# Rotary sum at the end of VectorE's slot, rotary tables scaled in pieces, and the root of the q/k norms as a power on GpSimd

**Profiler page.** One profiled execution on the slowest core, in us unless ns is written; L12 is line 12 of the kernel. 1 busy time (PEld: TensorE's weight loads), 2 busy tenths in 40 slices (PEclk: granted clock), 3 DMA queues, 4 the chain that ended last, 5 costly groups with the idle time before them and its releaser, 6 DMA issues.

```text
span 945.2 us, 15647 instructions; the slowest of 8 cores (935.3 to 945.2 us)
## 1 busy us (share of the span) xinstructions
PE 780.3 (83%) x5045; PEld 404.4 (43%) x5112; DVE 497.9 (53%) x900; ACT 302.7 (32%) x567; POOL 136.4 (14%) x146
## 2 busy tenths in 40 slices
PE   1366755565699999999978888868999999999998
PEld 1133322222344444444445555544444444444443
DVE  1367777777455555555537888873332223322333
ACT  3467533323222222222326656551111111112000
POOL 1522354544300000000000000000000000000000
PEclk9789999999799999999999999987999999999999
DMA  7456242900539122311230000042220223200694
GB/s 187 112 150 174 42 68 45 45 7 1 84 45 184 35 45 45 46 18 28 46 52 2 2 1 2 2 80 77 45 39 11 42 45 45 43 4 1 224 312 154
DMA packets 32655, 61.17 MB, mean 65 GB/s; under 512 B 12160, under 2 KB 13056, under 8 KB 32000
## 3 DMA queue, kind: packets, MB, share of 16 engines
q0 software_dynamic: 20304, 26.39, 20.3%
q1 hardware_dynamic: 12272, 33.79, 11.3%
HBM read 76.97 MB, written 13.51 MB: 96 GB/s over the span
## 4 chain that ended last, share of the span: by engine, by line
PE 61%; DVE 11%; issue 9%; POOL 8%; ACT 4%; DMA 4%; DVEq 1%; SPq 1%; ACTq 0%; POOLq 0%
PE p_pair L433 25%; PE p_pair L338 25%; POOL s_tS L819 7%; PE p_pair L446 6%; ACT s_PT L545 3%; DVE s_qn L607 3%; DVE s_onb L742 2%; DMA s_xbuf<-xin 2%; DMA s_stT<-state_t 2%; PE p_pair L412 1%; PE p_pair L403 1%; PE p_pair L365 1%; DVE s_xnb L572 1%; DVE s_rq L603 1%; PE p_pair L314 1%
## 5 line engine op out<-in xcount | busy, mean ns | idle before, releaser
L338 PE MATMUL p_pair<-s_xnT,s_ring 128*128 128x512 bf16 (+2 forms) x1256 | 236.2, 349 | 2.1 <-ACT s_qT L476 0.8
L338 PEld LDWEIGHTS p_pair<-s_xnT,s_ring 128*128 128x128 bf16 x1280 | 116.3, 99 | 121.8 <-issue 1.3
L433 PE MATMUL p_pair<-s_xnT,s_ring 128*128 128x512 bf16 (+1 forms) x616 | 130.0, 350 | 2.6 <-DVE s_qT L708 1.1
L314 PE MATMUL p_pair<-s_wqkv,s_xnT 128*128 128x512 bf16 x402 | 104.2, 401 | 6.8 <-DMA s_wqkv<-w_qkv 5.6
L433 PEld LDWEIGHTS p_pair<-s_xnT,s_ring 128*128 128x128 bf16 x640 | 58.9, 100 | 62.4 <-issue 3.0
L403 PE MATMUL p_pair<-s_xnT,s_wza 128*128 128x256 bf16 (+1 forms) x576 | 66.5, 271 | 20.3 <-DVE s_za L723 15.1
L300 PE MATMUL p_pair<-s_ident,s_qb 128*128 128x128 bf16 x172 | 18.8, 225 | 63.4 <-DVE s_qb L595 62.3
L757 DVE TENSOR_TENSOR s_m<-s_sgb,p_pair 128x512 f32<-128x512 f32 (+1 forms) x40 | 24.3, 608 | 87.9 <-PE p_pair L433 87.3
L545 ACT ACTIVATE s_PT<-p_pair 128x1024 bf16<-128x1024 f32 x66 | 64.1, 1021 | 17.4 <-PE p_pair L365 17.4
L819 POOL TENSOR_TENSOR s_tS<-s_qn,s_tabq 128x512 f32<-128x512 f32 x34 | 59.8, 1757 | 64.8 <-DVE s_qn L607 64.8
L433 PE MATMUL p_pair<-s_obT,s_ring 128*128 128x512 bf16 (+1 forms) x320 | 65.8, 349 | 0.0
(11 more groups left out here) (90 smaller groups left out, 878.0 us busy)
## 6 DMA issues: line engine op xcount, KB each, us to landing
s_xbuf<-xin SPq DMA_DIRECT2D x18, 512.0 KB, 6.5
s_xo<-xin SPq DMA_DIRECT2D x17, 512.0 KB, 6.5
y<-s_xo SPq DMA_DIRECT2D x34, 256.0 KB, 4.2
s_ring<-w_b POOLq DMA_DIRECT2D x32, 256.0 KB, 4.6
s_ring<-w_g POOLq DMA_DIRECT2D x32, 256.0 KB, 4.7
s_wqkv<-w_qkv POOLq DMA_DIRECT2D x6, 512.0 KB, 11.0
s_wza<-w_za POOLq DMA_DIRECT2D x8, 256.0 KB, 9.0
s_wo<-w_o POOLq DMA_DIRECT2D x2, 1024.0 KB, 11.5
```

What stands on the lines that cost most here:

```text
L314: ins = e.matmul(bank(n % 4), lhsT=xnT[:, k, ucol(u)], rhs=wqkv[w][:, k, :], start=(k == 0), stop=(k == 7))
L338: ins = e.matmul(o, lhsT=ring[ch % RING][:, k, :], rhs=xnT[:, k, c0:c0 + width], start=(k == 0), stop=(k == 7))
L433: ins = e.matmul(o, lhsT=ring[ch % RING][:, k, :], rhs=src[:, k, c0:c0 + w], start=(k == 0), stop=(k == 7))
```

**Starting point.**

| what | value |
|---|---|
| measured time, median of 3 | 948.69 us (947.61 to 950.45) |
| time of the profiled execution | 946.44 us |
| its span, slowest core | 945.2 us (8 cores: 935.3 to 945.2) |
| busy: TensorE, VectorE, ScalarE, GpSimd | 780.3, 497.9, 302.7, 136.4 us |
| sine product L819, GpSimd, 128x512 | 34 times, mean 1757 ns |
| chain of waits, 0 to 260 us: sine product L819 / norm product L607 / issue | 23.8% / 10.2% / 17.2% |

**Reference program.**

```python
xn = _rms_norm(h, norm_w)
p = jnp.einsum('ntd,de->nte', xn, w_in)
q, k, v, z_a, b, c, hc, z_b, g_a, g_b = jnp.split(p, _split_points(), axis=-1)
q = _rope(_rms_norm(q.reshape(n, t, N_HEADS, HEAD_DIM), q_norm_w), pos)      # 16 heads of 64
k = _rope(_rms_norm(k.reshape(n, t, N_KV_HEADS, HEAD_DIM), k_norm_w), pos)   # 4 heads of 64

def _rms_norm(x, w):
    r = lax.rsqrt(jnp.mean(x * x, axis=-1, keepdims=True) + EPS)
    return x * r * w
def _rope(x, pos):        # cos, sin of pos * inv
    return concatenate([x1 * cos - x2 * sin, x2 * cos + x1 * sin])
```

**Change tried.** The rotary sum of item t-3 moves from the first to the last place in VectorE's slot. The root on ScalarE and the reciprocal on VectorE go; in their place GpSimd makes, right behind the sine product of the item before, a multiply-add and a power of -0.5 on the 128x4 or 128x8 head sums. The key table is scaled in three pieces at the start, and the query table only at item 12. What is left out below are the new tile `mhalf`, 128x8, which holds -0.5, and the names of the new semaphores.

```diff
@@ -492,12 +493,6 @@
                             e.copy(out=vf[:], in_=bank(n % 4)[:, 256:512]).then_inc(s_vf, 1)
                         e.copy(out=V65[:, u, :, 0:64],
                                in_=bank(n % 4)[:, 256:512].rearrange("p (g d) -> p g d", d=64)).then_inc(s_v, 1)
-                    e.wait_ge(s_ssum, n + 1)
-                    if n >= 2:
-                        e.wait_ge(s_rinv, n - 1)
-                        e.wait_ge(s_qn, n - 1)
-                    e.activation(out=rq[n % 2][:, 0:nh], in_=ssq[n % 2][:, 0:nh], func=AF.Sqrt, bias=EPS,
-                                 scale=1.0 / 64).then_inc(s_rt, 1)
 
             e.wait_ge(d_const, 96)
             e.wait_ge(s_qtr, NQ)
...
@@ -575,6 +570,38 @@
             e.wait_ge(d_nw, 16)
             norm_x(0)
             for t in range(NQ + 4):
+                if 0 <= t - 2 < NQ:
+                    n = t - 2
+                    kind, u = QITEMS[n]
+                    nh, tab = (4, tabk) if kind == "kv" else (8, tabq)
+                    e.wait_ge(s_rt, n + 1)
+                    if kind == "kv":
+                        e.wait_ge(s_v, n + 1)
+                    if n >= 2:
+                        e.wait_ge(s_tS, n - 1)
+                    e.tensor_tensor(out=heads(qn[n % 2], nh), in0=heads(bank(n % 4), nh),
+                                    in1=rq[n % 2][:, 0:nh].unsqueeze(2).broadcast_to([128, nh, 64]),
+                                    op=ALU.mult).then_inc(s_qn, 1)
+                    e.wait_ge(s_qn, n + 1)
+                    if kind == "kv":
+                        e.wait_ge(s_tabk, 1 if n < 2 else (2 if u < 8 else 3))
+                    else:
+                        e.wait_ge(s_tabq, 1)
+                    if n >= 2:
+                        e.wait_ge(s_rope, n - 1)
+                    e.tensor_tensor(out=heads(tC[n % 2], nh), in0=heads(qn[n % 2], nh),
+                                    in1=tab[:, u, 0, :].unsqueeze(1).broadcast_to([128, nh, 64]),
+                                    op=ALU.mult).then_inc(s_tC, 1)
+                if t + 1 < NX:
+                    norm_x(t + 1)
+                if 0 <= t - 1 < NQ:
+                    n = t - 1
+                    nh = 4 if QITEMS[n][0] == "kv" else 8
+                    e.wait_ge(s_sq, n + 1)
+                    if n >= 2:
+                        e.wait_ge(s_rinv, n - 1)
+                    e.tensor_reduce(out=ssq[n % 2][:, 0:nh], in_=heads(sq[n % 2], nh), axis=AX.X,
+                                    op=ALU.add).then_inc(s_ssum, 1)
                 if 0 <= t - 3 < NQ:
                     n = t - 3
                     kind, u = QITEMS[n]
...
@@ -595,36 +622,6 @@
                         e.tensor_tensor(out=qb[n % 2][:, 0:nh * 64].rearrange("p (h t d) -> p h t d", t=2, d=32),
                                         in0=tC[n % 2][:, 0:nh * 64].rearrange("p (h t d) -> p h t d", t=2, d=32),
                                         in1=swapped(tS[n % 2], nh), op=ALU.add).then_inc(s_rope, 1)
-                if 0 <= t - 2 < NQ:
-                    n = t - 2
-                    kind, u = QITEMS[n]
-                    nh, tab = (4, tabk) if kind == "kv" else (8, tabq)
-                    e.wait_ge(s_rt, n + 1)
-                    e.reciprocal(out=rq[n % 2][:, 0:nh], in_=rq[n % 2][:, 0:nh]).then_inc(s_rinv, 1)
-                    e.wait_ge(s_rinv, n + 1)
-                    if n >= 2:
-                        e.wait_ge(s_tS, n - 1)
-                    e.tensor_tensor(out=heads(qn[n % 2], nh), in0=heads(bank(n % 4), nh),
-                                    in1=rq[n % 2][:, 0:nh].unsqueeze(2).broadcast_to([128, nh, 64]),
-                                    op=ALU.mult).then_inc(s_qn, 1)
-                    e.wait_ge(s_qn, n + 1)
-                    if n == 0:
-                        e.wait_ge(s_tabq, 2)
-                    if n >= 2:
-                        e.wait_ge(s_rope, n - 1)
-                    e.tensor_tensor(out=heads(tC[n % 2], nh), in0=heads(qn[n % 2], nh),
-                                    in1=tab[:, u, 0, :].unsqueeze(1).broadcast_to([128, nh, 64]),
-                                    op=ALU.mult).then_inc(s_tC, 1)
-                if t + 1 < NX:
-                    norm_x(t + 1)
-                if 0 <= t - 1 < NQ:
-                    n = t - 1
-                    nh = 4 if QITEMS[n][0] == "kv" else 8
-                    e.wait_ge(s_sq, n + 1)
-                    if n >= 2:
-                        e.wait_ge(s_rt, n - 1)
-                    e.tensor_reduce(out=ssq[n % 2][:, 0:nh], in_=heads(sq[n % 2], nh), axis=AX.X,
-                                    op=ALU.add).then_inc(s_ssum, 1)
 
             e.wait_ge(s_usin, 1)
             e.wait_ge(s_qtr, NQ)
...
@@ -784,23 +781,42 @@
                 for h in range(2):
                     e.dma_start(out=wqkv[i][:, 4 * h:4 * h + 4, :], in_=wq_d[i, :, 4 * h:4 * h + 4, :]).then_inc(d_wq[i], 16)
 
+            def root(n):
+
+                nh = 4 if QITEMS[n][0] == "kv" else 8
+                e.wait_ge(s_ssum, n + 1)
+                if n >= 2:
+                    e.wait_ge(s_qn, n - 1)
+                e.tensor_scalar(out=rq[n % 2][:, 0:nh], in0=ssq[n % 2][:, 0:nh], scalar1=1.0 / 64, scalar2=EPS,
+                                op0=ALU.mult, op1=ALU.add).then_inc(s_rinv, 1)
+                e.wait_ge(s_rinv, n + 1)
+                e.tensor_tensor(out=rq[n % 2][:, 0:nh], in0=rq[n % 2][:, 0:nh], in1=mhalf[:, 0:nh],
+                                op=ALU.pow).then_inc(s_rt, 1)
+
             e.dma_start(out=ident[:], in_=ident_d).then_inc(d_id, 16)
+            e.memset(mhalf[:], -0.5).then_inc(s_mh, 1)
+            e.wait_ge(s_mh, 1)
             load_wq(0)
             e.memset(V65[:, :, :, 64:65], 2.0)
             e.memset(V65c[:, :, :, 64:65], 2.0).then_inc(s_ones, 1)
             e.wait_ge(d_const, 96)
             e.wait_ge(d_tab, 16)
-            e.tensor_tensor(out=tabk[:].rearrange("p u c d -> p (u c) d"), in0=tabq[:].rearrange("p u c d -> p (u c) d"),
-                            in1=wkb[:].unsqueeze(1).broadcast_to([128, 2 * NU, 64]), op=ALU.mult).then_inc(s_tabq, 1)
-            e.wait_ge(s_tabq, 1)
-            e.tensor_tensor(out=tabq[:].rearrange("p u c d -> p (u c) d"), in0=tabq[:].rearrange("p u c d -> p (u c) d"),
-                            in1=wqb[:].unsqueeze(1).broadcast_to([128, 2 * NU, 64]), op=ALU.mult).then_inc(s_tabq, 1)
-            e.wait_ge(s_tabq, 2)
+            for i, (u0, u1) in enumerate(((SAMPLE, NU), (0, 8), (8, 16))):
+                e.tensor_tensor(out=tabk[:, u0:u1, :, :].rearrange("p u c d -> p (u c) d"),
+                                in0=tabq[:, u0:u1, :, :].rearrange("p u c d -> p (u c) d"),
+                                in1=wkb[:].unsqueeze(1).broadcast_to([128, 2 * (u1 - u0), 64]),
+                                op=ALU.mult).then_inc(s_tabk, 1)
+            root(0)
             for n in range(NQ):
                 kind, u = QITEMS[n]
                 nh, tab = (4, tabk) if kind == "kv" else (8, tabq)
                 if n == 2:
                     load_wq(1)
+                elif n == 12:
+                    e.wait_ge(s_tabk, 3)
+                    e.tensor_tensor(out=tabq[:].rearrange("p u c d -> p (u c) d"),
+                                    in0=tabq[:].rearrange("p u c d -> p (u c) d"),
+                                    in1=wqb[:].unsqueeze(1).broadcast_to([128, 2 * NU, 64]), op=ALU.mult).then_inc(s_tabq, 1)
                 elif n == 10:
                     load_wq(2)
                 elif 18 <= n < 18 + RING:
...
@@ -814,11 +830,17 @@
                     e.dma_start(out=masks[:], in_=masks_d).then_inc(d_mask, 16)
                     e.dma_start(out=cmask[:], in_=cmask_d).then_inc(d_mask, 16)
                 e.wait_ge(s_qn, n + 1)
+                if kind == "kv":
+                    e.wait_ge(s_tabk, 1 if n < 2 else (2 if u < 8 else 3))
+                else:
+                    e.wait_ge(s_tabq, 1)
                 if n >= 2:
                     e.wait_ge(s_rope, n - 1)
                 e.tensor_tensor(out=heads(tS[n % 2], nh), in0=heads(qn[n % 2], nh),
                                 in1=tab[:, u, 1, :].unsqueeze(1).broadcast_to([128, nh, 64]),
                                 op=ALU.mult).then_inc(s_tS, 1)
+                if n + 1 < NQ:
+                    root(n + 1)
             e.wait_ge(s_rope, NQ)
             e.wait_ge(s_qtr, NQ)
             e.wait_ge(d_kv[15], 32)
```

More of the change, by code:

```diff
@@ L126, in build_program @@
         den = [sb("den%d" % i, 109792 + 32 * i, [128, 8]) for i in range(2)]
+        mhalf = sb("mhalf", 109952, [128, 8])
         cpo = sb("cpo", 109856, [128, 8, 2])
@@ L190, in build_program @@
                                                         sem("k_f32"), sem("q_turned"), sem("q_evicted"))
-        s_tabq, s_ones, s_usin = sem("tables_done"), sem("ones_done"), sem("state_copied")
```

(1 more changed line is left out.)

**Effect.** New time over old: 1.0955, so slower.

The changed kernel takes 1040.5 us (median) against 949.11 us for the kernel before, measured beside it: ratio 1.0955, 95% interval 1.0926 to 1.0985. It is slower by 91.4 us, and above the forecast range.

A forecast was written before the change was run, and what follows sets the result against it. The prediction took a ring through rotary sum, projection and head sum to bound the query items: 4.75 us against 3.90, less 0.05 overlap. 34 items times 0.8 is 27 us; 948.7 + 27 = 976 us, range 958 to 998.

The forecast's parts named there:

- The ring: Query items: rotary sum, transposes, projection, square, head sum wait on each other in turn; 4.75 us an item, 0.85 over 3.90.
- The projection's term: Query items: the projection matmuls on TensorE, put at 1.89 us of the 4.75 us an item.
- the worst: Query items: TensorE idles longer, its clock falls, and a projection at the 1.2 GHz level adds up to 1.9 us each.
- The power on GpSimd: Query items: both root operations lie beside the projection's path, with about 1.9 us of room; the power had no measured row.
- GpSimd's own ring: Query items: sine product 1.77 us, norm product 0.69, hand-overs 0.4, plus the root operations on GpSimd.
- the case that the projection is not held by the rotary sum: Query items: only GpSimd's operations bind, about 3.45 us with a root of 0.6; kernel near 933 us; 0.07 for faster.
- The key/value items: Items ahead of the query stretch: should stay near their present pace.
- The query table's move: Scaling of 5.04 us leaves the start and returns at item 12, holding that item's sine product; counted as nothing.

**Why the prediction was wrong in size and right in kind.**

**Main cause: the rotary sum behind the head sum closes a ring through the projection, and the waits in that ring hold TensorE's clock at its 1.2 GHz level for most of the query stretch.** I had forecast 976 us, with a range of 958 to 998; it took 1040.5. With the rotary sum moved and nothing else changed, the kernel took 1025.7 us against 950.6, 75 of the 91 us that the whole change lost; with six more matmuls behind each projection, which keep TensorE busy and the clock at 1.00, that kernel took 975.5.

**The ring: right.** I had reasoned that with the rotary sum last in VectorE's slot, each projection waits for a rotary sum which waits for the head sum of the projection before, and had summed it to 4.75 us an item, 4.70 with overlap. With the sum moved and TensorE kept busy by six matmuls that nobody reads, an item took 4.59 us, the kernel 975.5. At full clock the ring is worth (4.59 - 3.91) x 33 = 22 us; I had 27. That this kernel's time meets my 976 is partly luck: in its trace the first query item was already 4.4 us late (114.15 for 109.72).

**The projection's term: mis-sized, the step that failed.** I put the projection at the 1.89 us that it took in the kernel before and left the low clock to the end of my range: I had named 1.9 us more for an item as the worst, which is 65 us over 34 items, but the range ended 22 us above the forecast. In the changed kernel eight projection matmuls took up to 3.62 us, the granted clock was 0.64 in the mean from 120 to 240 us (the 1.2 GHz level is 0.5), and an item took 6.12 us. With the sum moved alone it was 6.14 at a clock of 0.60, with the extra matmuls 4.59 at 1.00: the clock cost 1.55 us an item, 51 us, more than twice the ring itself. It was not an event now and then, as my range had it, but the state of most of the stretch: the ring puts a wait of 2.5 us into each item, where the kernel before had 1.75 at a clock of 0.99, and a slower projection lengthens the ring, which keeps the waits. The Trainium skill says in "TensorE: Matmul & The Clock Gate", section "What's actually happening", that "the default state is throttled, and activity releases the throttle". The granted clocks of 0.60 without the extra matmuls and 1.00 with them agree.

**The power on GpSimd: hidden in the query stretch, as I had said, but for another reason.** I had left 1.9 us for the two root operations before GpSimd's own ring would bind; the 0.6 us that I took for a root in the case that the projection is not held by the rotary sum had no row, and the traces show 2.0 to 2.35 us for a query item's two root operations. In the changed kernel with TensorE kept busy they took 0.52 and 1.64 us with 0.15 between, 2.31 together, and the step was 5.38 us instead of 4.59. So with the clock given back the changed kernel still took 1016.4 us in the traced run, above my range: there the root binds. They are hidden in the changed kernel only because the slow projections stretch the ring to 6.1 us: the step is the same with the power (6.12) and without it (6.14). With the rotary sum put back first, the change still lost 60 us (1010.6), at 5.36 us an item, bound by sine product, root operations and norm product in turn. Each half of the change loses by itself, 75 and 60 us, and the two don't add: together they lost 91.

**The key/value items: wrong.** I had left them at their pace; the first query head sum came 19.0 us later (128.73 for 109.72). Here the power is on the path, between head sum and norm product. The first timeline is of the kernel before, with ScalarE's root and VectorE's reciprocal between the two rows, the second of the changed kernel:

```profile
64.19 0.42 DVE L626 TENSOR_REDUCE s_ssq<-s_sq 128x4 f32<-128x256 f32 x1 [0.86 <-ACT s_sq L484]
...
65.47 0.42 DVE L607 TENSOR_TENSOR s_qn<-p_pair,s_rq 128x256 f32<-128x256 f32 x1 [0.17 <-DVE s_rq L603]
```

```profile
60.07 0.42 DVE L603 TENSOR_REDUCE s_ssq<-s_sq 128x4 f32<-128x256 f32 x1 [0.16 <-ACT s_sq L485]
...
60.72 0.19 POOL L790 TENSOR_SCALAR s_rq<-s_ssq 128x4 f32<-128x4 f32 x1 [1.88 <-DVE s_ssq L603]
...
61.06 1.01 POOL L793 TENSOR_TENSOR s_rq<-s_rq,s_mhalf 128x4 f32<-128x4 f32 x1
...
62.30 0.42 DVE L582 TENSOR_TENSOR s_qn<-p_pair,s_rq 128x256 f32<-128x256 f32 x1 [1.48 <-POOL s_rq L793]
```

Head sum to norm product is 2.23 us; before, it is 1.28. The 0.95 more makes 17 us if each of the 18 items pays it, an estimate. The traces split the 19.0 roughly. 2.5 of it is the start: GpSimd begins to scale the tables when the last constant has landed, at 29.32 us for 26.78, and this moves from trace to trace (25.89 to 29.32 in six; 29.09 with the sum moved alone, whose start is that of the kernel before). Counted from there, the first query head sum came 16.5 us later; with the sum moved alone 1.5, with the root and the tables changed alone 13.0. How much of this is slower matmuls is not settled: from 25 to 110 us the granted clock was 0.76 in the changed kernel and 0.88 before.

**The query table's move: counted as nothing, it shows a stall of 3.9 us against a gain of 2.7.** I had expected it to hold item 12's sine product. Scaled at item 12 it held GpSimd for 5.04 us, and VectorE's cosine product with it (4.39 us); the step of the head sums there was 8.86 us (95.80 to 104.66) where 4.94 lies ahead of it, a stall of 3.9. At the start, from the first scaling to the second head sum it was 9.6 us instead of 12.3 (29.32 to 38.90, 26.78 to 39.11), and so in all six traces, three of either kind: a gain of 2.7, less than the 5.04 that left, since the first item's root now stands there. The tables were not tried by themselves, so what of either reaches the end isn't shown.

**What to carry to other kernels.**

In a software pipeline over engines that each take their instructions in program order, the place of an operation in its slot is a dependence as much as a semaphore is. Before moving one to the end, follow what it releases through the other engines, back to the operation that now stands ahead of it; if the way round takes one slot instead of two, its whole length becomes the step. Where such a ring holds a projection, sum the ring at both levels of the clock, and don't leave the low one to the tail of a range when each turn adds to TensorE's waits. More matmuls that nobody reads gave back 50 us in the kernel with the sum moved alone, which is a quick way to tell the clock's share from the ring's, as long as nothing else binds next: in the whole change the same matmuls gave back only about 20, since GpSimd's ring was then the longer one.

**What the runs showed of the hardware that was not expected.**

- TensorE was busy longer at the low clock and yet stayed there: 70.55 of 120 us at a clock of 0.64 in the changed kernel, against 65.23 of 120 at 0.99 in the kernel before. At the low level the same matmuls fill more time (3.62 us for 1.89), so here the larger busy share stood beside the lower clock.
- A power of 128x4 elements took 1.01 us on GpSimd and one of 128x8 took 1.64, against 0.19 to 0.20 for a multiply-add of either shape undisturbed. So the power costs about 0.16 us for each further column ((1.64 - 1.01) / 4), on top of about 0.4, an estimate from these two shapes. Beside VectorE's rotary sum the wider one took 2.00.
- VectorE's products of two SBUF operands and GpSimd's operations held each other up. A 128x256 cosine product, 0.42 us alone, took 4.39 when it started 0.93 us into GpSimd's table scaling and ended 0.28 after it (98.68 to 103.07 against 97.75 to 102.79). The head sum, with one operand, ran at 0.68 beside GpSimd's sine product. The sine product of 128x512 itself took 1.25 to 1.28 us in the one or two items of each trace where it had no cosine product beside it (175.77 in the kernel before, where the cosine product ended at 175.75), and 1.77 to 1.81 where it started 0.02 to 0.05 behind one, as in nearly all items. So by these rows it is held for about 0.5 us, an estimate, in each item of the kernel before, whose step is 3.9. The Trainium skill has this in "SBUF — State Buffer", section "Who interferes with whom": a VectorE instruction with two SBUF inputs contends with a GpSimd instruction that reads SBUF, and the order of issue decides which of them is held. These rows agree.
